# One batch for the samples' attention in the mixer stage of a decoder step

## The edit

Cached keys and values of all eight samples get a buffer of their own. The values are loaded from GpSimd's queue ahead of its other work, the keys and queries from SP's. The products and sums of the samples' scores are put between the heads of the prompt's attention on VectorE, sample h behind head h. The scores of all samples are then turned at once to 64 rows (8 samples x 8 heads), with one softmax over them. The own scores and own probabilities go through a small buffer in HBM to change their layout. The values are mixed by matmuls with the probabilities as weights, each sample on one of four column strips of 32, with 24 rows of zeros in each; VectorE keeps in each row the head that belongs to it, two matmuls for each group sum the heads, and one store writes the eight rows. The tile prod also holds the prompt's queries and keys before they are turned.

```diff
-    K_LOADS, V_LOADS = 16 * (GROUPS + 3), 16 * (GROUPS + 1)
+    ROWS_S = NS * HEADS
+    STRIPS = 4
...
-        qkn = m.sb("qkn", [P, (NQ + NK) * P])
+
+        prod = m.sb("prod", [P, 2, ATT])
+        qkn = prod[:].rearrange("p a c -> p (a c)")[:, 0:(NQ + NK) * P]
...
-            arow = m.sb("arow", [1, ATT])
-        ones = m.sb("ones", [P, 1])
+
+        k_s, v_s = m.sb("k_s", [P, NS, ATT]), m.sb("v_s", [P, NS, ATT])
+        qb = m.sb("qb", [P, 2, ATT])
+        own = m.sb("own", [NS, 2, ATT])
+        oself, pself = m.sb("oself", [NS, HEADS, GROUPS]), m.sb("pself", [NS, HEADS, GROUPS])
+        s24 = m.sb("s24", [P, GROUPS, ROWS_S])
+        srow = m.sb("srow", [ROWS_S, GROUPS, P + 1])
+        sst = m.sb("sst", [ROWS_S, 3])
+        pT = m.sb("pT", [P, GROUPS, NS, P // STRIPS])
+        head_of_row = m.sb("head_of_row", [P, HEADS])
+        sample_of_row = m.sb("sample_of_row", [P, 2, NS])
...
+        mixed_in = [[psS[:, g] for g in range(GROUPS)], [psP[:, 0], psP[:, 1], psO[:, 1]]]
...
+        def cached(g, b, c):
+
+            dil = WINDOWS[g][1]
+            return cache[g][0, b:b + 1].rearrange("a (j s) c h d -> (a j) s c (h d)", s=dil)[:, 0, c]
...
             def load_qk(r):
-                if not isinstance(r, int):
-                    sp.wait_ge(S["x_full"], F + 1 + TURNS * r)
                 sp.dma_start(qkn[:, 0:ATT], flat(fold[:, ds(r, 1), 0:ATT])).then_inc(S["qk_in"], 16)
                 sp.dma_start(qkn[:, ATT:], flat(fold[:, ds(r, 1), ATT + GW:2 * ATT])).then_inc(S["qk_in"], 16)
 
             repeat(sp, F, load_qk)
 
-            def load_sample(i):
-                for j in range(2):
-                    b = 2 * i + j
-                    row = proj_d[ds(b + SEQ, 1), :]
-                    cached = [cache[g][0, ds(b, 1)].rearrange("a (j s) c h d -> (a j) s c (h d)", s=dil)[:, 0]
-                              for g, (win, dil) in enumerate(WINDOWS)]
-                    ours = lambda c: row[:, c * ATT:(c + 1) * ATT].rearrange("a (g h d) -> (a h) g d", g=GROUPS, h=HEADS)
-                    after(sp, S["s_k_used"], b - 1)
-                    for g in range(GROUPS):
-                        sp.dma_start(k_s[:, j, g], cached[g][:, 0]).then_inc(sk_in[j], 16)
-                    sp.dma_start(qb[:, j], bcast(row[:, 0:ATT], P)).then_inc(sk_in[j], 16)
-                    for c in range(2):
-                        sp.dma_start(own[:, j, c], ours(c)).then_inc(sk_in[j], 16)
-                    after(sp, S["s_v_used"], b - 1)
-                    for g in range(GROUPS):
-                        sp.dma_start(v_s[:, j, g], cached[g][:, 1]).then_inc(sv_in[j], 16)
-                    sp.dma_start(own[:, j, 2], ours(2)).then_inc(sv_in[j], 16)
...
+            sp.dma_start(own[:].rearrange("b a c -> b (a c)"), proj_d[SEQ:TOK, 0:V0]).then_inc(S["own_in"], 16)
+            for b in range(NS):
+                for g in range(GROUPS):
+                    sp.dma_start(k_s[:, b, g * GW:(g + 1) * GW], cached(g, b, 0)).then_inc(sk_in[b], 16)
+                if b >= 2:
+                    sp.wait_ge(S["q_used"], b - 1)
+                sp.dma_start(qb[:, b % 2], bcast(proj_d[SEQ + b:SEQ + b + 1, 0:ATT], P)).then_inc(qb_in[b % 2], 16)
+                if b == 1:
+                    sp.wait_ge(S["self_set"], 1)
+                    sp.dma_start(self_d[0], oself[:].rearrange("b h g -> b (h g)")).then_inc(S["self_stored"], 16)
+                    sp.wait_ge(S["self_stored"], 16)
+                    with nc.allow_non_contiguous_dma(reason="one score of each row and group"):
+                        sp.dma_start(srow[:, :, P:P + 1], self_d[0].rearrange("b (h g o) -> (b h) g o", g=GROUPS, o=1))\
+                          .then_inc(S["self_in"], 16)
+                    sp.dma_start(own[:, 1], proj_d[SEQ:TOK, V0:V0 + ATT]).then_inc(S["own_in"], 16)
...
+            sp.wait_ge(S["s_probs"], 1)
+            with nc.allow_non_contiguous_dma(reason="one probability of each row and group"):
+                sp.dma_start(self_d[1].rearrange("b (h g o) -> (b h) g o", g=GROUPS, o=1), srow[:, :, P:P + 1])\
+                  .then_inc(S["pself_stored"], 16)
+            sp.wait_ge(S["pself_stored"], 16)
+            sp.dma_start(pself[:].rearrange("b h g -> b (h g)"), self_d[1]).then_inc(S["pself_in"], 16)
+            sp.wait_ge(S["s_out"], 1)
+            sp.dma_start(mix_d[SEQ:TOK, 0:ATT], own[:, 0]).then_inc(S["s_stored"], 16)
...
         def _(pool):
+            for b in range(NS):
+                for g in range(GROUPS):
+                    pool.dma_start(v_s[:, b, g * GW:(g + 1) * GW], cached(g, b, 1)).then_inc(sv_in[b], 16)
             pool.wait_ge(S["g_const"], 16 * (4 + 2 * GM_HEADS))
             nc.gpsimd.affine_select(out=wn[:], in_=wn[:], compare_op=ALU.is_ge, fill=0.0, base=0,
                                     pattern=[[0, GM_HEADS], [-1, P]], channel_multiplier=1).then_inc(S["g_masked"], 1)
...
-            chain.link(nc.gpsimd.memset(ones[:], 1.0))
-
+            chain.link(nc.gpsimd.memset(pT[:], 0.0))
+            chain.link(nc.gpsimd.memset(sample_of_row[:], 0.0))
...
-            dve.wait_ge(S["masks"], 8)
+            dve.wait_ge(S["masks"], 9)
...
+            chain.link(nc.vector.tensor_reduce(head_of_row[:], ident[:].rearrange("p (s a) -> p a s", s=STRIPS)[:, 0:HEADS],
+                                               AX_X, ALU.add))
+            for half in range(2):
+                chain.link(nc.vector.tensor_reduce(sample_of_row[:, half, half * STRIPS:(half + 1) * STRIPS],
+                                                   ident[:].rearrange("p (s a) -> p s a", s=STRIPS), AX_X, ALU.add))
+
+
+            c = Chain(dve, S["schain"])
+            dve.wait_ge(S["own_in"], 16)
+            c.link(nc.vector.tensor_tensor(own[:, 1], own[:, 0], own[:, 1], ALU.mult))
+            c.link(nc.vector.tensor_reduce(oself[:].rearrange("b h g -> b g h"),
+                                           own[:, 1].rearrange("b (g h d) -> b g h d", g=GROUPS, h=HEADS), AX_X, ALU.add))
+            nc.vector.tensor_scalar(oself[:], oself[:], SCALE, None, ALU.mult).then_inc(S["self_set"], 1)
+
+            def product_of(b):
+                dve.wait_ge(sk_in[b], 16 * GROUPS)
+                dve.wait_ge(qb_in[b % 2], 16 * (b // 2 + 1))
+                if b >= 2:
+                    dve.wait_ge(S["s_scored"], b - 1)
+                nc.vector.tensor_tensor(prod[:, b % 2], k_s[:, b], qb[:, b % 2], ALU.mult).then_inc(S["q_used"], 1)
+
+            def sums_of(b):
+                dve.wait_ge(S["q_used"], b + 1)
+                nc.vector.tensor_reduce(s24[:, :, b * HEADS:(b + 1) * HEADS],
+                                        prod[:, b % 2].rearrange("p (g h d) -> p g h d", g=GROUPS, h=HEADS),
...
+                    product_of(h)
+                    if h:
+                        sums_of(h - 1)
...
-            def sample_pair(i):
-                c = Chain(dve, S["schain"], 2 * LINKS * i)
-                grouped = lambda a: a.rearrange("p (g w) -> p g w", g=GROUPS)
-                for j in range(2):
-
-                    dve.wait_ge(sk_in[j], K_LOADS * i + K_LOADS)
-                    after(dve, S["s_mixed"], 2 * i + j - 1)
-                    c.link(nc.vector.tensor_tensor(grouped(prod[:, j]), k_s[:, j], grouped(qb[:, j]), ALU.mult))
-                    nc.vector.tensor_reduce(s24[:, j], prod[:, j].rearrange("p (g h d) -> p g h d", g=GROUPS, h=HEADS),
-                                            AX_X, ALU.add).then_inc(S["s_scored"], 1)
-
-                    c.link(nc.vector.tensor_tensor(oprod[:, j], own[:, j, 0], own[:, j, 1], ALU.mult))
-                    c.link(nc.vector.tensor_reduce(oself[:, j, :, 0], oprod[:, j], AX_X, ALU.add))
-                    nc.vector.tensor_scalar(srow[:, j, :, P:P + 1], oself[:, j], SCALE, None, ALU.mult)\
...
-                    dve.wait_ge(S["s_turned"], b + 1)
-                    c.link(nc.vector.tensor_scalar(srow[:, j, :, 0:P],
-                                                   psP[0:HEADS, j, 0:GROUPS * P].rearrange("h (g k) -> h g k", g=GROUPS),
-                                                   SCALE, None, ALU.mult))
-                    row = srow[:, j].rearrange("h g k -> h (g k)")
-                    nc.vector.tensor_reduce(sst[:, j, 0:1], row, AX_X, ALU.max, negate=True).then_inc(S["s_max"], 1)
-                for j in range(2):
-                    b = 2 * i + j
-                    row = srow[:, j].rearrange("h g k -> h (g k)")
-                    dve.wait_ge(S["s_exp"], b + 1)
-                    c.link(nc.vector.reciprocal(sst[:, j, 2:3], sst[:, j, 1:2]))
-                    nc.vector.tensor_scalar(row, row, sst[:, j, 2:3], None, ALU.mult).then_inc(S["s_probs"], 1)
-                for j in range(2):
-
-                    b = 2 * i + j
-                    dve.wait_ge(S["s_probs"], b + 1)
-                    dve.wait_ge(sv_in[j], V_LOADS * i + V_LOADS)
```

(185 more changed lines are left out.)

1 line of the change is left out of this document (removed).

## What the kernel has to compute

```python
DEC_BATCH, ATT_HD, ATT_HEADS_PER_GROUP = 8, 64, 8
DIL_PAIRS = ((128, 1), (512, 4), (2048, 16))
...
def dilated_attn_sample(q, k, v, buf, window, dil):
    kall = jnp.concatenate([buf[:, :, 0].astype(jnp.float32), k.astype(jnp.float32)], axis=1)
    vall = jnp.concatenate([buf[:, :, 1].astype(jnp.float32), v.astype(jnp.float32)], axis=1)
    idx = nbuf + jnp.arange(T)[:, None] - dil * jnp.arange(J + 1)[None, :]
    kg = kall[:, idxc]
    vg = vall[:, idxc]
    s = jnp.einsum('bthd,btjhd->bthj', q.astype(jnp.float32), kg) * (hd ** -0.5)
    m = jnp.max(s, axis=-1, keepdims=True)
    p = jnp.exp(s - m)
    den = jnp.sum(p, axis=-1, keepdims=True)
    o = jnp.einsum('bthj,btjhd->bthd', p / den, vg)
    lse = (m + jnp.log(den))[..., 0]
    return o, lse
...
    alpha = jax.nn.softmax(jnp.stack(lses, axis=0), axis=0)
    att = jnp.stack([alpha[g][..., None] * outs[g] for g in range(N_DIL)], axis=2)
```

## Where the time went without the edit

| what | value |
| --- | --- |
| time, median of 3 runs | 4250.6 us (4250.1 to 4261.91) |
| the profiled execution | 4254.69 us, its span 4252.8 us |
| busy over the span | PE 3163.2 us (74%), DVE 2168.9 us (51%), ACT 888.9 us (21%), POOL 1250.7 us (29%) |
| DMA rate over the span | 346 GB/s |
| DMA rate in the first five of 40 slices of the span | 358, 409, 264, 273, 240 GB/s |
| DMA rate in the next two slices, 532 to 744 us | 105, 97 GB/s |
| loads of cached keys | x24, 256.0 KB each |

### Its profile

How to read it: one execution, slowest core, us unless ns; L and a number is a source line. 1 busy time by engine, 2 the same in 40 slices (tenths; PEclk the granted TensorE clock), 3 DMA queues, 4 the chain that set the end, 5 groups by cost and what they waited for, 6 DMA issues and landing times. The chain is left out here.

```text
span 4252.8 us, 35672 instructions
## 1 busy us (share of the span) xinstructions
PE 3163.2 (74%) x11696; PEld 1682.1 (40%) x11696; DVE 2168.9 (51%) x3377; ACT 888.9 (21%) x2196; POOL 1250.7 (29%) x1081
## 2 busy tenths in 40 slices
PE   5549666565788989885978777777777778777776
PEld 1129622563444556773543232223332323222321
DVE  0111253207777766334435555556666666565553
ACT  0000111112113435112012222222222222222222
POOL 0000000003444541121233343333444444344332
PEclk7779855787889999897999999999999999999998
DMA  9978733568999997785879999999999999999997
GB/s 358 409 264 273 240 105 97 176 226 325 358 384 365 392 356 249 259 301 195 306 287 422 422 422 421 422 422 422 421 422 422 422 422 422 422 422 422 422 422 317
DMA packets 408145, 1470.85 MB, mean 346 GB/s; under 512 B 43261, under 2 KB 231013, under 8 KB 267241
## 3 DMA queue, kind: packets, MB, share of 16 engines
q0 software_dynamic: 150352, 1092.11, 62.4%
q1 hardware_dynamic: 232866, 364.09, 24.6%
q10 hardware_dynamic: 24824, 13.37, 1.1%
HBM read 1434.43 MB, written 39.86 MB: 347 GB/s over the span
## 5 line engine op out<-in xcount | busy, mean ns | idle before, releaser
L2203 PE MATMUL exp_acc<-slots_v,exp_diag 128*128 128x512 f32 x1600 | 758.2, 620 | 259.2 <-ACT exp_diag L2143 246.2
L2203 PE MATMUL exp_acc<-exp_v_more,exp_diag 128*128 128x512 f32 x1568 | 748.1, 628 | 217.4 <-ACT exp_diag L2143 214.5
L498 DVE CUSTOM_DVE_ANT_0 slots_u<-slots_u,exp_h_odd 128x2048 f32<-128x2048 f32 x256 | 586.8, 2292 | 538.0 <-DMA slots_u<-in_expert_u_dram,experts 535.4
L498 DVE CUSTOM_DVE_ANT_0 slots_u<-slots_u,slots_h 128x2048 f32<-128x2048 f32 x256 | 585.0, 2289 | 247.3 <-DMA slots_u<-in_expert_u_dram,experts 215.4
L2053 POOL DMA_INDIRECT slots_u<-in_expert_u_dram,experts x392 | 381.3, 973 | 1056.2 <-DVE slots_dots L498 967.4
L1565 PE MATMUL front_low<-front_hT,front_w 128*128 128x384 f32 x1408 | 499.7, 506 | 113.8 <-DMA front_w<-in_w_in_dram 110.2
L2203 PEld LDWEIGHTS exp_acc<-slots_v,exp_diag 128*128 128x128 f32 x1600 | 297.8, 195 | 719.0 <-ACT exp_diag L2143 405.5
L2203 PEld LDWEIGHTS exp_acc<-exp_v_more,exp_diag 128*128 128x128 f32 x1568 | 299.0, 198 | 665.3 <-issue 457.1
L504 ACT ACTIVATE slots_gelu<-slots_dots 128x1 f32<-128x1 f32 x520 | 105.6, 203 | 1644.3 <-DVE slots_dots L498 1631.3
L485 POOL DMA_INDIRECT slots_u<-in_expert_u_dram,experts x120 | 236.9, 1974 | 670.0 <-DVE slots_sum L518 632.7
L518 DVE SCALAR_TENSOR_TENSOR slots_sum<-slots_v,slots_weight,slots_sum 128x2048 f32<-128x2048 f32 x116 | 272.0, 2345 | 242.9 <-ACT slots_weight L511 242.9
(11 more groups left out here) (336 smaller groups left out, 2542.9 us busy)
## 6 DMA issues: line engine op xcount, KB each, us to landing
ada_w<-in_w_ada_dram SPq DMA_DIRECT2D x48, 2048.0 KB, 23.8
proj_w<-in_w_in_dram SPq DMA_DIRECT2D x22, 2048.0 KB, 8.1
front_w<-in_w_in_dram SPq DMA_DIRECT2D x22, 2048.0 KB, 29.5
out_w<-in_w_out_dram SPq DMA_DIRECT2D x16, 2048.0 KB, 8.3
route_w<-in_w_q_dram SPq DMA_DIRECT2D x16, 2048.0 KB
slots_u<-in_expert_u_dram,experts POOLq DMA_INDIRECT x512, 17.3
exp_h_s<-h_d SPq DMA_DIRECT2D x8, 1024.0 KB, 9.7
mix_k_s<-in_cache_kv_dil_dram SPq DMA_DIRECT2D x24, 256.0 KB
```

Source lines behind the costliest of these rows:

```text
L498: self.nc.vector.tensor_tensor_reduce(u, u, h2, 1.0, 0.0, ALU.mult, ALU.add, self.dots[:, e:e + 1])\
L2203: last = nc.tensor.matmul(acc[:, c * N:(c + 1) * N], lhsT, rows[:, c * N:(c + 1) * N], **flags)
```

## Measured

New time over old: 0.9766, so faster.

The changed kernel takes 4153.2 us (median of 4 runs, 4149.9 to 4160.2) against 4251.0 us for the kernel before in the same comparison: a ratio of 0.9766, 95% interval 0.9746 to 0.9787, or 97.8 us less. The profiled execution took 4152.53 us, its span is 4150.7 us.

The account below looks back on a forecast made before the run. A chain, not an engine, was taken to bound the samples' part: first head at 552 us, heads to 598, a 23 us tail to about 621 against 717, 96 us less; with 6 us set aside, 4161 us, range 4146 to 4184.

Parts of the forecast that it names:

- 6 us set aside: In the mixer stage: 6 us allowed for loads of keys, values and queries that come late, some 20 MB within 90 us.
- the first head: Start of the prompt's heads in the mixer stage: predicted to move from 538.8 to 552 us.
- the heads: The prompt's attention heads: predicted bound by VectorE, some 5.6 us a head, 46 us, to 598 us.
- the chain behind them: Tail after the heads, from the last sum to the store: predicted as one chain of 23 us, to about 621 us.
- the mixing: In the tail on TensorE: 24 matmuls, estimated at 6 us from the overlap of four column strips in the first stage.
- the 24 issues on GpSimd: Before the first head: GpSimd first issues 24 loads at 0.65 us each, 15.6 us.
- 8 us of delay for the masks: Before the first head: the masks, and VectorE behind them, were predicted to begin 8 us later.
- 5 us for the own scores: Before the first head: the own scores were predicted to put in 5 us.
- the eighth sum: The last sum of the samples' scores, the first term of the tail: 1.8 us.
- The softmax: In the tail behind the heads: one softmax, predicted at 4 us.
- The strongest case for the other side: Mixer stage loads run no faster than the old 4.6 MB in 35 us, giving 4270 us; chance of slower 0.02.
- 96 one-row matmuls: In the old samples' part on TensorE: 96 matmuls of one output row, 1.04 us each, about 90 us, removed.

## Review

### Why the prediction held, and where its terms were off

The prediction was 4161 us with a range of 4146 to 4184 us, a saving of 96 us less 6 us set aside. The kernel took 4153.2 us, 97.8 us less than before. The direction, the place and the mechanism held; several terms of the sum did not, and that the total came within 8 us is in part luck: the first head came 5 us later than forecast, the heads took 7 us less, the chain behind them 2 us more, and the 6 us set aside were not needed. The forecast's terms for that chain also add up to 24 us and not to its 23 us.

**The main cause.** Before, the eight samples were worked through in four pairs behind the prompt's attention, each pair a chain of 35 us in which TensorE and VectorE mostly took turns, 151 us from 566 to 717 us; after, what is left behind the last head is one chain of 24.7 us (595.9 to 620.6 us). The largest single part is the sum over partitions by a matmul with a column of ones, one output row wide: with 7/8 of its columns taken away in the kernel before, and nothing batched, the kernel took 4196.9 us, 53.7 us less (at most 9 us of it by a narrower copy of the sums). A pair fell from 35 to 23 us, and VectorE's wait for the sums, 44.8 us before, was gone. In the changed kernel the probabilities are the weights, so the product with the values and most of that sum are one matmul. The rest lies mostly in VectorE's work: its 79 us in the old stretch shrank to 10 us behind the heads, with some 26 us moved between the prompt's heads. Put back behind the heads in the changed kernel, that moved work cost 20.4 us (4173.6 us). Of what is gone, 30 us are two groups of the kernel before, the product of the values with the probabilities and the spreading of the own values:

```profile
L698 DVE TENSOR_TENSOR mix_prod<-mix_v_s,mix_pT 128x512 f32<-128x512 f32 x24 | 15.2, 688 | 0.3
L819 DVE TENSOR_TENSOR mix_spread<-mix_oprod,ident 8x512 f32<-8x512 f32 x24 | 15.1, 674 | 0.3
```

What is left of the 97.8 us when 53.7 and 20.4 are taken off, some 24 us, comes from these groups and from the one softmax for all samples, by the traces alone; no run takes them apart.

**The strips.** The prediction took 6 us for the mixing, that is the 24 matmuls of probabilities and values, from the overlap of four strips in the first stage. It was 7.9 us. With the same matmuls all on one strip it was 23.1 us and the stage 16.0 us longer, so the overlap is real and worth about 15 us. The 24 matmuls are 48 records, twelve sets of four, that start 0.85 us apart at a granted clock of 0.50: 10.2 us at that clock throughout (an estimate). Only because the clock rose to 1.00 at 607.3 us, where the starts are 0.43 us apart, was it 7.9 us. The Trainium skill, page "TensorE: Matmul & The Clock Gate", section "Measured speedup vs the span model", has 2.38 times for three column tiles; here the four gave 23.1 / 7.9 = 2.9 times, though with different shares of the time at the higher clock; at the same granted clock, four records started on four strips in the time of one on one strip.

**The first head (forecast 552 us, measured 557.3).** The sum had the 24 issues on GpSimd (15.6 us estimated, 12.8 measured), 8 us of delay for the masks and 5 us for the own scores, but not what the loads do to other loads. The masks came 10.0 us later, since GpSimd, done with the issues, still waited 4.0 us for small constants; VectorE waited 4.1 us for the samples' own rows, and the own scores with two small set-ups took 4.5 us: 18.6 us in all. Both waits were for small loads under way beside 6.3 MB of values. With the values' loads issued behind the masks the same wait for the own rows was gone, the first head began at 543.8 us, and the kernel took 4139.0 us, 14.3 us less. The Trainium skill, page "DMA: Bandwidth & Descriptors", section "Issuing engines are not separate DMA queues", says that transfers started from different engines interleave on the same 16 DMA engines. The traces agree: of the first six loads of keys, the median took 21.2 us to land with the values ahead and 10.0 us with them behind.

**The heads (forecast 5.6 us each and 46 us, measured 5.0 and 38.6).** VectorE sets the pace, as forecast: 38.8 of 40 us busy. The mis-sized term is the time of a head: its seven durations add to 5.3 us and not 5.6, and the next instruction often starts before the one before ends (a sum of 1.75 us from 562.90 us, the next instruction at 564.56 us). The forecast's 46 us is also 1.2 us more than eight times 5.6, and it counted the eighth sum (1.75 us) both here and in the chain behind the heads; only seven of the sums stand between the heads. Together this won back 7 us. The 26 us of moved work made the heads 11 us longer, as VectorE had stood idle for 14 of their 27.7 us before.

**The chain behind the heads (forecast 23 us, measured 24.7)** was right within 2 us, with two compensations inside it. The softmax took 2.6 us (598.6 to 601.2 us) and not 4, against 1.9 us more for the mixing. And the forecast said nothing of a rise of the clock: the granted clock went from 0.50 (1.2 GHz) to 1.00 (2.4 GHz) at 607.3 us, after TensorE had been busy without a break from 602.2 us. Behind that point stand six sets of mixing records and twelve records of the sums over heads, one after the other, each 0.43 us after the last and not 0.85: at the lower clock the chain would have been some 8 us longer (an estimate from these starts). That it came near the forecast is luck.

**The late loads (6 us set aside)** never came: VectorE had no wait for keys or queries between the heads. The strongest case for the other side, loads at the old pace of 4.6 MB in 35 us, took the rate of loads that waited for their buffers for a limit of the loads. From 498 to 538 us of the changed kernel they ran at 333 GB/s.

**One reading was wrong:** the prediction told of 96 one-row matmuls; they are 48, each recorded as two instructions. Their time, 90 us, was right as read. But it matters for a count carried over to new code: the 24 mixing matmuls are 48 records, and 24 records in fours at about 1 us would be just the 6 us forecast. Whether the forecast was made so it does not say.

### What to carry to other kernels

A sum over partitions by a column of ones pays for all of its columns to get one row of output (1.04 us for a record of 512 columns, 0.29 us for one of 64): look for a way to make the factor that is summed the weights instead, and put small outputs on different column strips (7.9 us in place of 23.1 here). Work of a side job goes between the steps of a loop that leaves the engine idle, priced by that engine's rows. Bulk loads issued early can delay the small loads and the masks that the first step waits for, here by 13.5 us: issue first what is needed first, and let the bulk follow.

### What the runs showed that was not expected

- Matmuls of different column strips need not be neighbours in the program to overlap. With the mixing ordered so that three matmuls of one strip stand in a row, records of a later strip and even of a later group of matmuls started first (a sum over heads, which stands behind all mixing matmuls in the program, at 610.23 us, a mixing matmul still at 611.22 us), and mixing took 10.4 us and not the 22 us or more that was expected. The Trainium skill, page "TensorE: Matmul & The Clock Gate", section "The mechanism", states that matmuls start and end strictly in program order; in this trace their starts do not, and the measurement decides. The trace models the ends of matmuls, so it can't show their order.
- The granted clock was 0.50 throughout the samples' part of the kernel before, where TensorE stood idle for 11.5 of the 35 us of a pair. In the changed kernel it rose to 1.00 at 607.3 us, with TensorE busy without a break since 602.2 us; with three matmuls of one strip in a row it rose at 604.4 us, with TensorE busy since 601.4 us. These are single profiles, and no run shows why the second rose sooner.
- The stretch from the end of the mixer stage to the last stage's load of its gains, which no edit touches, lasted 1447.5 to 1464.4 us in these profiles. So a few microseconds of a local change are better read from the stage than from one total.
